# Sums of squares added in f32 on GpSimd with one product per tile, and a reordered convolution loop, in a two-layer decoder trunk

## The edit

The squares of a tile are written in f32; the first goes straight into an accumulator, the other 15 are added to it by GpSimd, and one f32 product with a matrix of 1/D sums the partitions. To make room, the three reciprocal-root buffers become one. In the norm, multiplies alternate between GpSimd and DVE, and all scale-and-shift operations go to ACT (`norm_aff` is called without `split`); the bias add before the convolution goes to ACT. A background norm of a finished tile starts after the second projection of a unit. The convolution loop is reordered so that a chunk's weights are spread and its Toeplitz products made between the projections of the next; the LayerNorm's subtract and multiply work on four chunks at once. The modulation chain gets other pauses and paces. Left out of the diff below are buffer and resource declarations and an alias.

```diff
--- before.py
+++ after.py
@@ -249,15 +249,16 @@
     ahi = carve(ACOL)
     alo = carve(ACOL)
     adas = [carve(ACOL * 2, F32) for _ in range(NADA)]
-    rstd = [carve(TN * 2, F32) for _ in range(NT)]
+    rstd = [carve(TN * 2, F32)] * NT
     tf = [carve(TN * 2, F32) for _ in range(3)]
     nbuf = [carve(TN * 2, F32) for _ in range(2)]
     sq_at = cur[0]
-    sq = [carve(TN) for _ in range(3)]
+    sq = [carve(TN * 2, F32) for _ in range(2)]
+    sacc = carve(TN * 2, F32)
+    onesDf = carve(256, F32)
     identb = carve(128)
     maskb = carve(128)
     ones1 = carve(128)
-    onesD = carve(128)
     oneb = carve(16)
     epsc = carve(16, F32)
     condf = carve(32, F32)
...
@@ -387,7 +388,7 @@
             st["released"] += 1
         pump()
 
-    ada = {"dma": 0, "use": 0, "seq": list(ada_seq), "slots": {}, "gen": None, "credit": 0.0, "t": {}, "hold": False}
+    ada = {"dma": 0, "use": 0, "seq": list(ada_seq), "slots": {}, "gen": None, "credit": 0.0, "t": {}, "hold": False, "us": ADA_US}
     now = [0.0]
     r_pada = [R("pada") for _ in range(16)]
     free = [(adas[i], r_adas[i], "ada%d" % i, N_ADA) for i in range(NADA)]
@@ -534,10 +535,10 @@
         else:
             bgc[0] = 0.0
         now[0] += us
-        ada["credit"] = min(3.0, ada["credit"] + us / (ADA_BG_US if bgq else ADA_US))
+        ada["credit"] = min(3.0, ada["credit"] + us / (ADA_BG_US if bgq else ada["us"]))
         n = 0
         while ada["credit"] >= 1.0 and n < 3:
-            if ada_done(0, 0, 11) and (ada["hold"] or ada["t"].get(ada["use"], 0.0) + ADA_LAT > now[0]):
+            if ada["hold"] or (ada_done(0, 0, 11) and ada["t"].get(ada["use"], 0.0) + ADA_LAT > now[0]):
                 break
             ada["credit"] -= 1.0
             n += 1
@@ -551,15 +552,20 @@
             deferred.pop(0)()
 
     def stat(kc, ti):
-        k = kq[0] % 3
+        if kc == 0:
+            G.op("act", [r_x[kc][ti]], [r_sacc],
+                 lambda e: e.activation(out=sacc, in_=xs[:, kc, ts_[ti]], func=AF.Square))
+            return
+        k = kq[0] % 2
         kq[0] += 1
         G.op("act", [r_x[kc][ti]], [r_sq[k]],
-             lambda e, k=k: e.activation(out=sq[k], in_=xs[:, kc, ts_[ti]], func=AF.Square))
-
-        def pe():
-            G.op("pe", [r_sq[k], r_const], [r_st],
-                 lambda e: e.matmul(stb[:, 0:TN], lhsT=onesD, rhs=sq[k], start=(kc == 0), stop=(kc == KC - 1)))
-        deferred.append(pe)
+             lambda e: e.activation(out=sq[k], in_=xs[:, kc, ts_[ti]], func=AF.Square))
+        G.op("pool", [r_sq[k]], [r_sacc],
+             lambda e: e.tensor_tensor(out=sacc, in0=sacc, in1=sq[k], op=ALU.add))
+        if kc == KC - 1:
+            deferred.append(lambda: G.op(
+                "pe", [r_sacc, r_const], [r_st],
+                lambda e: e.matmul(stb[:, 0:TN], lhsT=onesDf, rhs=sacc, start=True, stop=True)))
 
     def rstd_of(ti, src, r_src):
         G.op("act", [r_src, r_const], [r_rstd[ti]],
@@ -575,7 +581,7 @@
     def norm_aff(idx, ti, kc, split=False):
         k = kc % 2
         rd = [r_nbuf[k], r_mods[idx][kc // 4], r_mods[idx][4 + kc // 4]]
-        if kc % 2 or not split:
+        if (kc % 2 and idx != 4) or not split:
             G.op("act", rd, [r_h[kc][ti]],
                  lambda e: e.activation(out=hb[:, kc, ts_[ti]], in_=nbuf[k], func=AF.Identity,
                                         bias=modv(idx, "shift")[:, kc:kc + 1], scale=modv(idx, "A")[:, kc:kc + 1]))
@@ -584,9 +590,9 @@
                  lambda e: e.tensor_scalar(out=hb[:, kc, ts_[ti]], in0=nbuf[k], scalar1=modv(idx, "A")[:, kc:kc + 1],
                                            scalar2=modv(idx, "shift")[:, kc:kc + 1], op0=ALU.mult, op1=ALU.add))
         if idx == 4:
-            G.op("pool" if kc % 2 == 0 else "dve", [r_mods[idx][8 + kc // 4]], [r_x[kc][ti]],
-                 lambda e: e.tensor_scalar(out=xs[:, kc, ts_[ti]], in0=xs[:, kc, ts_[ti]],
-                                           scalar1=modv(idx, "BG")[:, kc:kc + 1], scalar2=None, op0=ALU.add))
+            G.op("act", [r_mods[idx][8 + kc // 4]], [r_x[kc][ti]],
+                 lambda e: e.activation(out=xs[:, kc, ts_[ti]], in_=xs[:, kc, ts_[ti]], func=AF.Identity,
+                                        bias=modv(idx, "BG")[:, kc:kc + 1], scale=1.0))
 
     def norm_gen(idx, ti, on_kc=None, pre=False):
         if pre:
@@ -605,9 +611,9 @@
         yield
         for kc in range(KC + 1):
             if kc < KC:
-                norm_mul(idx, ti, kc, "dve" if pre and kc % 2 else "pool")
+                norm_mul(idx, ti, kc, "dve" if kc % 2 else "pool")
             if kc > 0:
-                norm_aff(idx, ti, kc - 1, split=not pre)
+                norm_aff(idx, ti, kc - 1)
                 if on_kc is not None:
                     on_kc(ti, kc - 1)
             if kc < KC:
@@ -725,10 +731,10 @@
         def in_unit(fc, ti, pc, rp, mid=None):
             za, zu = zpair()
             mm16(zb[za], pc, rp, 0, ti, r_zb[za], idx)
+            tick(2.4, rate)
+            mm16(zb[zu], pc, rp, 1, ti, r_zb[zu], idx)
             if mid is not None:
                 mid()
-            tick(2.4, rate)
-            mm16(zb[zu], pc, rp, 1, ti, r_zb[zu], idx)
             tb, rt = tnext()
             sl = fc % 16
             G.op("act", [r_zb[za]], [rt],
@@ -752,6 +758,8 @@
                         in_unit(q, ti, got[q][1], got[q][2], mid=enter_sub if ti == 0 and q == 0 else None)
                         if ti == NT - 1:
                             release(got[q][0])
+                            if idx == 0:
+                                ada["hold"] = False
                 nfc[0] = 4
                 return
             i, pc, rp = acquire(("fin", l, f, fc))
@@ -767,6 +775,7 @@
                 in_fc()
             if g == 0:
                 ada_until(lambda: ada_done(l, s, 11))
+                ada["us"] = ADA_US
             chunks = [(f0 + j) % 16 for j in range(n)]
             spec_of = lambda dq, g=g: ("fout", l, f, g, dq)
             if g < len(GROUPS) - 1:
@@ -993,8 +1002,9 @@
             release(i)
         ada_until(lambda: ada_done(l, 1, 11))
         for ep in range(6):
-            if ep == 4:
+            if ep == 3:
                 ada["hold"] = False
+                ada["us"] = 1.8
             u_pair(ep)
         out_group(idx, lambda dq: ("go", 0, dq), 8, AB, r_ab, list(range(8)))
         gin = [acquire(("gu", 6 + j)) for j in range(2)]
@@ -1007,6 +1017,8 @@
                         mid()
                 if ti == NT - 1:
                     release(gin[j][0])
+        ada_ready(idx + 1)
+        ada["us"] = ADA_US
         out_tilewise(idx, lambda dq: ("go", 1, dq), 8, AB, r_ab, list(range(8, 16)), on_next, pre)
 
     def conv(l, on_next):
@@ -1017,7 +1029,7 @@
         r_c2 = R("c2T")
         r_a1 = [R("acc1") for _ in range(NT)]
         r_a2 = [R("acc2") for _ in range(NT)]
-        r_od = R("onesDf")
+        r_od = r_const
         r_coX = [R("coX") for _ in range(2)]
         allab = [r_ab[c][t] for c in range(16) for t in range(NT)]
         cvr = r_tzw + r_yT[0] + r_yT[1] + [r_c2] + r_a1 + r_a2
@@ -1038,7 +1050,7 @@
             i_ = pc[p0:p0 + 32, 0:2048].rearrange("p (c w t) -> p c w t", c=32, w=2)
             o = o.rearrange("p c w t -> p (c w) t")
             i_ = i_.rearrange("p c w t -> p (c w) t")
-            if g % 2:
+            if g == 3 or (g == 1 and cc == KC - 1):
                 G.op("act", [rp], [r_tzw[g]], lambda e: e.activation(out=o, in_=i_, func=AF.Copy))
             else:
                 G.op("dve", [rp], [r_tzw[g]], lambda e: e.tensor_copy(out=o, in_=i_))
@@ -1085,12 +1097,20 @@
             else:
                 G.op("dve", [r_ybk], [r_c2], lambda e: e.tensor_copy(out=o, in_=i_))
 
+        lsq = {}
+
         def conv_out(cc, ti):
             G.op("dve", [r_c2], [r_x[cc][ti]],
                  lambda e: e.transpose(out=xs[:, cc, ts_[ti]], in_=c2T[:, ts_[ti]]))
             G.op("act", [r_sm], [r_x[cc][ti]],
                  lambda e: e.activation(out=xs[:, cc, ts_[ti]], in_=xs[:, cc, ts_[ti]], func=AF.Identity,
                                         bias=sm("dwb", cc, cc + 1), scale=1.0))
+            if cc == KC - 1:
+                tb, rt = tnext()
+                G.op("act", [r_x[cc][ti]], [rt],
+                     lambda e: e.activation(out=tb, in_=xs[:, cc, ts_[ti]], func=AF.Square))
+                lsq[ti] = (tb, rt)
+                return
             if cc == 0:
                 G.op("act", [r_x[cc][ti]], [r_a2[ti]],
                      lambda e: e.activation(out=acc2[:, ts_[ti]], in_=xs[:, cc, ts_[ti]], func=AF.Square))
@@ -1113,10 +1133,13 @@
             else:
                 z1, z2 = zone(), zone()
                 y1, y2 = (zb[z1], r_zb[z1]), (zb[z2], r_zb[z2])
-            G.op("pe", [r_a1[ti], r_od], [y1[1]],
-                 lambda e: e.matmul(y1[0][:, 0:TN], lhsT=onesDf, rhs=acc1[:, ts_[ti]], start=True, stop=True))
```

(138 more changed lines are left out.)

## What the kernel has to compute

```python
for i in range(DEPTH):
    mod = (cond @ ada_w[i] + ada_b[i]).reshape(bsz, 3, 3, D_MODEL)
    shift, scale, gate = mod[:, :, 0], mod[:, :, 1], mod[:, :, 2]
    h = modulate(rms_norm(x, norm_g[i, 0]), shift[:, 0], scale[:, 0])
    x = x + 0.5 * gate[:, 0, None, :] * swiglu_ffn(h, ffn_w_in[i, 0], ffn_w_out[i, 0])
    h = modulate(rms_norm(x, norm_g[i, 1]), shift[:, 1], scale[:, 1])
    # layer 0: chunked gMLP gating; layer 1: GLU, depthwise convolution (31 taps), LayerNorm, silu
    x = x + gate[:, 1, None, :] * mixer(h)
    h = modulate(rms_norm(x, norm_g[i, 2]), shift[:, 2], scale[:, 2])
    x = x + 0.5 * gate[:, 2, None, :] * swiglu_ffn(h, ffn_w_in[i, 1], ffn_w_out[i, 1])
return rms_norm(x, final_g)
```

## Where the time went without the edit

| what | before |
|---|---|
| median of 3 runs | 5172.81 us (5165.05 to 5811.63) |
| the profiled execution's own time | 5149.47 us |
| span of its slowest core | 5147.9 us |
| spans of the 8 cores | 5133.4 to 5147.9 us |
| TensorE busy | 4721.4 us (92%) |
| DVE busy | 2319.4 us (45%) |
| ACT busy | 892.3 us (17%) |
| GpSimd busy | 578.8 us (11%) |
| chain of waits, share of TensorE | 82% |

### Profiler output for the unedited kernel

One profiled execution on the slowest core, in us unless ns is written; L12 is line 12 of the kernel. 1 busy time (PEld: TensorE's weight loads), 2 busy tenths in 40 slices (PEclk: granted clock), 3 DMA queues, 4 the chain that ended last, 5 costly groups with the idle time before them and its releaser, 6 DMA issues.

```text
span 5147.9 us, 89384 instructions; the slowest of 8 cores (5133.4 to 5147.9 us)
## 1 busy us (share of the span) xinstructions
PE 4721.4 (92%) x31844; PEld 3046.3 (59%) x31856; DVE 2319.4 (45%) x3974; ACT 892.3 (17%) x1533; POOL 578.8 (11%) x750
## 2 busy tenths in 40 slices
PE   0599999998979999999999999998788799999998
PEld 0266666654545666666666666665455466666665
DVE  6435445564455254455633554466433521221245
ACT  1410000024304100000221000003334420000002
POOL 0100000012003000000120000004323320000000
PEclk9899999999989999999999999999888799999999
DMA  9676666655564666666556676675444344444453
GB/s 272 152 183 166 164 168 167 161 151 103 117 170 83 147 167 167 167 168 159 134 98 171 166 168 168 162 169 141 107 72 79 92 83 74 74 74 74 68 79 86
DMA packets 252636, 691.47 MB, mean 134 GB/s; under 512 B 26800, under 2 KB 61744, under 8 KB 215472
## 3 DMA queue, kind: packets, MB, share of 16 engines
q0 software_dynamic: 52240, 336.09, 37.8%
q1 hardware_dynamic: 199968, 349.66, 21.1%
HBM read 998.65 MB, written 23.07 MB: 198 GB/s over the span
## 4 chain that ended last, share of the span: by engine, by line
PE 82%; DVE 5%; DMA 4%; issue 3%; ACT 3%; POOL 1%; another core or an unknown queue 0%; DVEq 0%; SPq 0%; ACTq 0%; POOLq 0%
PE bank L666 51%; PE bank L682 24%; DMA SB<-adaw 3%; PE bank L1211 2%; DVE SB L430 2%; PE bank L853 2%; POOL SB L573 1%; PE bank L561 1%; ACT SB L1042 1%; DMA SB<-wstream 1%; PE bank L1075 1%; PE bank L1077 1%; ACT SB L580 0%; DVE SB L1090 0%
## 5 line engine op out<-in xcount | busy, mean ns | idle before, releaser
L666 PE MATMUL bank<-SB 128*128 128x352 bf16 x19200 | 2922.2, 315 | 41.1 <-DVE SB L588 22.1
L666 PEld LDWEIGHTS bank<-SB 128*128 128x128 bf16 x19200 | 1886.4, 98 | 1047.2 <-issue 42.3
L682 PE MATMUL bank<-SB 128*128 128x352 bf16 x9216 | 1423.6, 313 | 56.1 <-DVE SB L737 27.2
L682 PEld LDWEIGHTS bank<-SB 128*128 128x128 bf16 x9216 | 896.9, 98 | 540.6 <-issue 71.1
L430 DVE SCALAR_TENSOR_TENSOR SB<-SB 128x512 f32<-128x512 f32 x1080 | 813.8, 754 | 295.0 <-DMA SB<-adaw 259.9
L649 DVE SCALAR_TENSOR_TENSOR SB<-bank,SB 128x352 f32<-128x352 f32 x1296 | 748.8, 582 | 433.5 <-PE bank L682 357.2
L737 DVE TENSOR_TENSOR SB<-SB,bank 128x352 bf16<-128x352 f32 x528 | 274.3, 520 | 1382.6 <-PE bank L666 1367.1
L735 ACT ACTIVATE SB<-bank 128x352 f32<-128x352 f32 x528 | 243.9, 462 | 2530.2 <-PE bank L666 2433.6
L371 POOL DMA_DIRECT2D SB<-wstream x332 | 179.5, 541 | 3581.5 <-PE bank L666 2267.2
L573 POOL TENSOR_TENSOR SB<-SB 128x352 f32<-128x352 f32 x264 | 249.1, 958 | 587.1 <-DVE SB L603 377.3
L557 ACT ACTIVATE SB<-SB 128x352 bf16<-128x352 f32 x336 | 164.8, 495 | 299.4 <-DVE SB L649 269.1
(11 more groups left out here) (93 smaller groups left out, 1307.0 us busy)
## 6 DMA issues: line engine op xcount, KB each, us to landing
SB<-adaw SPq DMA_DIRECT2D x1152, 256.0 KB, 4.3
SB<-wstream POOLq DMA_DIRECT2D x288, 1024.0 KB, 9.8
SB<-wstream POOLq DMA_DIRECT2D x32, 768.0 KB, 7.9
xspill<-SB SPq DMA_DIRECT2D x20, 704.0 KB, 4.7
SB<-xspill SPq DMA_DIRECT2D x20, 704.0 KB, 8.0
SB<-xT SPq DMA_DIRECT2D x3, 2816.0 KB, 17.9
outT<-SB SPq DMA_DIRECT2D x12, 704.0 KB, 3.5
SB<-wstream POOLq DMA_DIRECT2D x16, 512.0 KB, 7.2
```

Of the source, the lines that this page charges most:

```text
L666: ins = e.matmul(bank[:, 0:TN], lhsT=pc[:, kc * 256 + half * 128:kc * 256 + half * 128 + 128], rhs=hb[:, kc, ts_[ti]], start=(kc == 0), st ...
L682: ins = e.matmul(ybk[:, 0:TN], lhsT=pc[:, j * 512 + dcl * 128:j * 512 + dcl * 128 + 128], rhs=src[:, chunks[j], ts_[ti]], start=(j == 0), ...
```

## Expected

TensorE was taken to bound the long feed-forward stretches, with gains where it waits or does movable work; 31 + 19 + 68 + 20 + 15 = 153 us of 5173 gave 5020 us, range 4935 to 5110 us.

## On the chip

The kernel now needs 0.72% less time.

| what | after |
|---|---|
| median of 5 runs | 5140.59 us (before, beside it: 5178.23 us) |
| ratio to before | 0.9928, 95% interval 0.9902 to 0.9954 |
| the profiled execution's own time | 5140.59 us |
| span of its slowest core | 5139.1 us |
| TensorE busy | 4714.3 us (92%) |

The kernel became 0.7% faster, about 37 us, where 153 us were forecast. So taken, the changed kernel's runs lie between 5128.4 and 5141.0 us.

The account below looks back on a forecast made before the run.

Parts of the forecast that it names:

- that GpSimd's work fits: In a tile of output work, GpSimd's 16 adds and 8 multiplies, 22 us, fit beside about 28 us of 192 matmuls.
- its way to fail: Squares, adds and norm multiplies queue on GpSimd and ACT; each of 21 products stalls TensorE some 7 us; near 5170 us.
- The products: On TensorE, 21 f32 products replace 336 sums-of-squares products: 31 us of busy time and 19 us of idle time won.
- 31 forecast: TensorE busy time won: 49 us of old sums-of-squares products go, 18 us of new f32 products come.
- the 18 forecast: TensorE time of the 21 new f32 products, one per tile and norm, at 0.84 us each: 18 us.
- 19 us forecast from idle time in front of the old products: Half of TensorE's 39 us of idle time in front of the old sums-of-squares products goes: 19 us won.
- The convolution: In the convolution stage, 68 us won from waits and 20 us from a clock that falls less.
- three quarters: Share credited of the convolution's 91 us of waits (weight spreading 52, bias add 22, first normalised tile 16): 68 us.
- the clock's 20 us: With gaps closed, the clock, granted at 0.75 around 3900 to 4050 us, falls less: 20 us won.
- Pauses and paces: At the end of the gMLP stage, modulation pauses and paces win 15 of 36 us of idle time.

## Review

### Why the prediction failed

It forecast faster by 153 us, and the kernel became about 37 us faster. The main cause is one term that the sum held at nothing: the 315 adds of squares on GpSimd cost about 87 us. Without them, all else as changed, the kernel took 5041.5 to 5053.1 us; with them 5128.4 to 5141.0 us. The two were run at different times; as ratios to the kernel before, run beside each, the cost is 81 us. With the old products put back it took 5072.2 to 5089.8 us, so the idea that gives the change its name loses some 54 us (45 us by the ratios), and the convolution loop and the pauses win more than that.

**The step that failed: that GpSimd's work fits.** The prediction set 22 us of adds and multiplies on GpSimd against 28 us of TensorE's work in a tile, and took the backlog to be covered by the projection unit in front of the product. The amount was about right: at the tile-by-tile end of the second feed-forward, three tiles and 111 us long, GpSimd was busy 63 us. But an amount says nothing of when. Adds and the norm's multiplies stand in one queue, each some 1.0 us, and each multiply feeds ACT, then DVE's next multiply, and behind that in DVE's queue the update of x that frees an output bank. So TensorE waited in two places: 29.4 us at the sums' products, for the last add, and 65.6 us at the output products, for the update of x. Without the adds the first wait is gone and the second is 44.1 us (60 to 71 us on the eight cores with the adds, 30 to 44 us without). When the adds ran but nothing read them, the second wait was still 66.4 us and the time 5089 us: about half of the loss is the adds' mere presence on GpSimd. The prediction had named the queueing as its way to fail, but looked for the stall at the 21 products alone.

**Left out of the sum: the wait for a chain of adds.** In the first feed-forward the norms of two tiles are made while TensorE has little else to do. Before, 16 products summed as the squares came. Now 15 adds follow each other, then the product, then the norm. TensorE's timeline there, in the changed kernel:

```profile
165.47 7.60 PE L672 MATMUL bank<-SB 128*128 128x352 bf16 x32 [3.60 <-ACT SB L586]
182.96 1.51 PE L568 MATMUL bank<-SB 128*128 128x352 f32 x2 [9.89 <-POOL SB L564]
184.27 16.32 PE L672 MATMUL bank<-SB 128*128 128x352 bf16 x96
205.77 6.25 PE L672 MATMUL bank<-SB 128*128 128x352 bf16 x32 [5.18 <-ACT SB L586]
222.50 1.51 PE L568 MATMUL bank<-SB 128*128 128x352 f32 x2 [10.48 <-POOL SB L564]
```

Two waits of 10 us for the adds stand in this stretch, which takes 103 us, 79 us without the adds, and 85 us when they run unread. The granted clock was 1.00 just before the first of these pauses, 0.85 in the 17 us after it and 0.80 in the 13 us after the second; over the stretch it was 0.80, and 0.91 without adds. TensorE was granted its lower level of 1.2 GHz for longer: the same f32 product took 1.51 us here and 0.76 us without the adds.

On the slowest core, and three others of the eight, the clock then stayed at 0.81 until about 390 us, although TensorE was busy without a gap from 300 us on; on the other four it was back at 1.00. The same 192 projections on the slowest core, then on one of the other four:

```profile
333.99 34.82 PE L672 MATMUL bank<-SB 128*128 128x352 bf16 x192
...
320.99 28.80 PE L672 MATMUL bank<-SB 128*128 128x352 bf16 x192
```

All projections together took 2945 us on these four cores and 2920 to 2925 us on the others, which is 20 to 25 of the 33 us by which TensorE's busy time exceeds that without adds. The kernel with the adds and the old convolution stage shows this on no core, so it is not a fixed price of the adds; what decides it stays open.

**The products: 50 us forecast, some 34 measured.** The busy time came: with the old products TensorE was busy 4717.4 us and with neither products nor adds 4681.0 us, 36 us less for 31 forecast. That the 21 new products took 18.8 us for the 18 forecast is in part luck. The forecast took 0.84 us, the mean of one record, for a product; but a product is two records, and by the same row three products took 4.4 us, 1.5 us each and so 31 us for 21. They came cheaper because most ran at the higher clock. Of the 19 us forecast from idle time in front of the old products nothing shows in the time: on the slowest cores the waits for the update of x and for squares were together 46.1 us with the products and 44.1 us with neither products nor adds, and where they fell more, on other cores, other waits grew.

**The convolution: 88 us forecast, about 46 measured (55 by the ratios).** With the old stage put back the kernel took 5175.5 to 5185.8 us. Two steps fell short. Of the three waits, 91 us, three quarters were to go and half did, 44 us: for the spread of weights 52 us became 26, for the first tile's norm 22 became 15, and the wait of the output product for its first tile fell from 16 to 5 us. And the clock's 20 us hardly came: the granted clock of the loop rose from 0.82 to 0.87, but its projections took 260 us before and 257 us after. The loop's gain, from 430 to 390 us, is idle time. The output products behind the loop also wait 14 us for the update of x; the new stage is not its cause, for it was 16 us with the old stage put back, 8 us without the adds and nothing with the old products put back.

**Pauses and paces: 15 us forecast at the end of the gMLP stage, about 9 measured there.** With the products put back, the stretch up to the first output group of the gMLP stage and that group itself took 167 us (103.1 and 63.9) for 176 before (87.3 and 88.9). The first stretch of the first feed-forward, which the forecast had not counted, took 91 us for 104, so that some 22 us came in all. These were read from traces; no run changed the pauses alone.

Put together, 46 for the convolution, 22 for the pauses and 34 for the products, less 87 for the adds, leave 15 us of the 37 us measured. Most of what is missing lies in comparing runs of different times: by the ratios 55, 22 and 35 less 81 leave 31 us. The low clock after the first stretch acts the same way, since of these profiles the changed kernel's alone has it: it makes the adds look dearer and the convolution stage look smaller. The term that the sum lacked is larger than each of its other errors either way.

### What to carry to other kernels

Before work is moved to an engine that is mostly idle (GpSimd was busy 11% of the span), follow its queue: ask which operation stands behind the new one there, and which engine waits for that operation, up to the PSUM bank that the matmuls need. A busy share tells only that the work fits in the sum, not that it fits between two operations that others wait for. And a sum that a TensorE product made as its parts came, at 0.147 us each, was not cheaper here as a serial chain of 1 us adds whose last link the next stage waits for.

### What was not expected of the hardware

DVE and GpSimd slow each other. Groups from 40 to 62 us, in the prologue, of the kernel before:

```profile
L430 DVE SCALAR_TENSOR_TENSOR SB<-SB 128x512 f32<-128x512 f32 x21 | 15.7, 746 | 2.1
```

and of the changed one, where the first tile's adds run beside it:

```profile
L431 DVE SCALAR_TENSOR_TENSOR SB<-SB 128x512 f32<-128x512 f32 x18 | 18.8, 1042 | 1.9
L564 POOL TENSOR_TENSOR SB<-SB 128x352 f32<-128x352 f32 x10 | 11.9, 1188 | 1.4
```

DVE's operation on two SBUF inputs takes 1042 ns beside the adds for 746 without them (770 in the kernel without adds), and the adds themselves 1188 ns for 994 on average over the span. The prologue, which this chain bounds, takes 165.5 us for 159.5 in the kernel without adds. At the tile-by-tile end of the second feed-forward DVE's norm multiply took 671 ns without adds, 784 beside adds that nothing reads, which take one buffer as both inputs, and 1002 beside the real ones. The update of x, which reads one input from PSUM, kept its 0.58 us. The Trainium skill, "GPSIMD Engine Reference", section "Specifications", says that GpSimd's SBUF interfaces are shared with VectorE, with contention for DVE instructions that have two SBUF inputs; by that rule the trace agrees, with 1042 against 746 ns. The Trainium skill, "GPSIMD Engine Reference", section "When to use GPSIMD" (table "Engine selection"), calls the engine about two times slower than VectorE for elementwise operations with two inputs; the traces agree, with 1037 ns on GpSimd and 554 on DVE for the same multiply of 128x352 in the prologue of the kernel without adds.
